# Scaling of the two feed-forward layers moved from VectorE to ScalarE and GpSimd, and from the residual to the gate

**Profile.** One profiled execution on the slowest core, in us unless ns is written; L12 is line 12 of the kernel. 1 busy time (PEld: TensorE's weight loads), 2 busy tenths in 40 slices (PEclk: granted clock), 3 DMA queues, 4 the chain that ended last, 5 costly groups with the idle time before them and its releaser, 6 DMA issues.

```text
span 1675.9 us, 30270 instructions
## 1 busy us (share of the span) xinstructions
PE 1652.3 (99%) x12006; PEld 1540.9 (92%) x12006; DVE 1237.3 (74%) x1894; ACT 934.3 (56%) x1138; POOL 237.0 (14%) x329
## 2 busy tenths in 40 slices
PE   8999999999999999999999999999999999999999
PEld 8899999999999999988888888999999888899987
DVE  6775467999998666666766767787799555769974
ACT  7875565545555555554554554786555357555542
POOL 0000000003757767301101000000000000000000
PEclk9999999999999999999999999999999999999999
DMA  8345244776555555777777776633555544345553
GB/s 303 129 158 190 103 179 139 227 235 216 186 177 189 189 189 189 270 238 241 237 243 237 240 244 220 232 127 126 184 198 198 190 163 151 126 152 202 202 186 116
DMA packets 73948, 323.40 MB, mean 193 GB/s; under 512 B 8679, under 2 KB 8935, under 8 KB 55888
## 3 DMA queue, kind: packets, MB, share of 16 engines
q1 hardware_dynamic: 58880, 285.18, 49.7%
q0 software_dynamic: 5568, 19.38, 3.8%
q10 hardware_dynamic: 9360, 16.92, 2.7%
HBM read 303.62 MB, written 17.83 MB: 192 GB/s over the span
## 4 chain that ended last, share of the span: by engine, by line
PE 82%; DVE 12%; ACT 4%; issue 1%; DMA 0%; SPq 0%; DVEq 0%; ACTq 0%
PE bank L598 13%; PE bank L599 13%; PE bank L600 13%; PE bank L980 7%; PE bank L979 7%; PE bank L981 7%; PE bank L932 5%; PE bank L935 5%; PE bank L936 5%; DVE lo_u L2261 3%; PE bank L944 2%; DVE wlo L1884 2%; DVE oh L2272 1%; ACT whi L1327 1%; DVE pos L2159 1%
## 5 line engine op out<-in xcount | busy, mean ns | idle before, releaser
L1561 ACT ACTIVATE hi_u<-raw_u 128x1024 fp32r<-128x1024 f32 x256 | 271.8, 1062 | 280.6 <-PE bank L979 165.1
L1884 DVE TENSOR_TENSOR wlo<-raw,whi 128x2048 fp32r<-128x2048 f32 x137 | 314.1, 2292 | 112.0 <-PE bank L598 84.8
L1327 ACT ACTIVATE whi<-raw 128x2048 fp32r<-128x2048 f32 x137 | 263.1, 1921 | 73.3 <-PE bank L598 70.5
L932 PE MATMUL bank<-xh,hi_u 128*128 128x256 f32 x1024 | 292.4, 286 | 1.3 <-DVE lo_u L2261 1.1
L2261 DVE TENSOR_TENSOR lo_u<-raw_u,hi_u 128x1024 fp32r<-128x1024 f32 x192 | 238.2, 1240 | 72.6 <-PE bank L932 63.3
L935 PE MATMUL bank<-xl,hi_u 128*128 128x256 f32 x1024 | 285.9, 279 | 0.0
L936 PE MATMUL bank<-xh,lo_u 128*128 128x256 f32 x1024 | 285.8, 279 | 0.0
L598 PE MATMUL bank<-nh,whi 128*128 128x256 f32 x904 | 251.7, 278 | 2.1 <-DVE wlo L1884 0.9
L600 PE MATMUL bank<-nh,wlo 128*128 128x256 f32 x904 | 250.3, 277 | 0.0
L599 PE MATMUL bank<-nl,whi 128*128 128x256 f32 x904 | 250.3, 277 | 0.0
L518 POOL TENSOR_SCALAR oh<-kept,sel_T 128x128 f32<-128x128 f32 x256 | 199.5, 795 | 253.8 <-ACT sel_T L1611 170.0
(11 more groups left out here) (410 smaller groups left out, 3355.2 us busy)
## 6 DMA issues: line engine op xcount, KB each, us to landing
raw<-in_weights SPq DMA_DIRECT2D x138, 1024.0 KB, 4.8
raw_u<-in_experts SPq DMA_DIRECT2D x256, 512.0 KB, 4.2
aside<-a_out ACTq DMA_DIRECT2D x64, 256.0 KB, 3.5
a_in<-aside POOLq DMA_DIRECT2D x64, 256.0 KB, 3.7
const<-in_const SPq DMA_DIRECT2D x1, 1409.0 KB, 8.8
const<-in_const POOLq DMA_DIRECT2D x1, 1409.0 KB, 6.1
h<-in_x SPq DMA_DIRECT2D x2, 512.0 KB, 4.8
raw<-in_weights SPq DMA_DIRECT2D x4, 256.0 KB, 6.1
```

The source lines that it names most:

```text
L932: mm = pe.matmul(out, w[0][:, kp], xh[:, k, :], start=(k == 0), stop=False)
L1327: a(A(whi[:, n % HIGH, :], raw[:, n % RAW, :], ACT.Copy), S("weights_hi"))
L1561: a(A(hi_u[:, u % HIGH_U, :], raw_u[:, u % RAW_U, :], ACT.Copy), S("unit_high"))
L1884: v(V.tensor_tensor(wlo[:, n % LOW, :], raw[:, n % RAW, :], whi[:, n % HIGH, :].bitcast(F32), ALU.subtract), S("weights_split"))
```

**Timings so far.**

- time, median of 3: 1678.11 us (1677.7 to 1680.47)
- profiled execution: 1677.7 us, span 1675.9 us, granted clock 0.999
- PE busy: 1652.3 us (99%)
- DVE busy: 1237.3 us (74%)
- ACT busy: 934.3 us (56%)
- POOL busy: 237.0 us (14%)
- chain that ended last: PE 82%, DVE 12%, ACT 4%
- up projections: 1187 to 1310 us and 1497 to 1620 us of the span

**Computes.**

```python
def conv_ffn(hn, w_up, conv_w, conv_b, w_down):
    s = hn.shape[1]
    u, v = jnp.split(hn @ w_up, 2, axis=-1)
    up = jnp.pad(u, ((0, 0), (CONV_WIDTH - 1, 0), (0, 0)))
    uc = conv_b + conv_w[0] * up[:, 0:s]
    for j in range(1, CONV_WIDTH):
        uc = uc + conv_w[j] * up[:, j:j + s]
    return (jax.nn.silu(uc) * v) @ w_down
...
        hn = rms_norm(h, ffn_norm_g[layer])
        h = h + conv_ffn(hn, ffn_w_up[layer], ffn_conv_w[layer], ffn_conv_b[layer], ffn_w_down[layer]).astype(h.dtype)
```

**Modification.** ScalarE copies u from PSUM to a new tile `u_raw`; GpSimd multiplies it by `spread` into `upad`, from where VectorE convolves as before. GpSimd also multiplies the silu by `spread` in place before VectorE multiplies it by v, so the down projection comes out scaled, and the residual is a plain add on VectorE instead of a multiply and add with `root`.

```diff
--- before.py
+++ after.py
@@ -412,6 +412,7 @@
         upad = f5("upad", 2, T + 2)
         fc = f5("fc", 2, T)
         fs = f5("fs", 2, T)
+        u_raw = f5("u_raw", 2, T)
         gated = f5("gated", 2, T)
 
         o6 = Area(ARENA2)
@@ -540,8 +541,33 @@
             pool.dma_start(const[:, :], t["const"][:, N_KEPT:]).then_inc(S("const_back"), 16)
             pool.dma_start(rows[:, :], t["rows"][0:N_ROWS].partition_broadcast(P)).then_inc(S("rows_back"), 16)
 
+            def scaled_ffn(layer):
+
+                pool.wait_ge(S("spread_made"), 1 + layer)
+
+                def u_part(m):
+                    s_ = m % 2
+                    pool.wait_ge(S("u_copied"), 22 * layer + m + 1)
+                    if m == 0:
+                        pool.wait_ge(S("u_pad"), layer + 1)
+                    if m >= 2 or layer:
+                        pool.wait_ge(S("u_sum"), 22 * layer + m - 1)
+                    pool.tensor_tensor(upad[:, s_, 2:T + 2], u_raw[:, s_, :], spread[:, :], ALU.mult).then_inc(S("u_scaled"), 1)
+
+                def gate_part(m):
+                    pool.wait_ge(S("u_silu"), 22 * layer + m + 1)
+                    pool.tensor_tensor(fs[:, m % 2, :], fs[:, m % 2, :], spread[:, :], ALU.mult).then_inc(S("silu_scaled"), 1)
+
+                for m in range(22):
+                    u_part(m)
+                    if m:
+                        gate_part(m - 1)
+                gate_part(21)
+
+            scaled_ffn(0)
             pool.wait_ge(S("odd_free"), 1)
             pool.dma_start(walpha[0:17, :], t["walpha"]).then_inc(S("walpha_loaded"), 16)
+            scaled_ffn(1)
 
 
         @block.tensor
@@ -1718,6 +1744,10 @@
                 point(SLOT_OF[up])
                 for m in range(22):
                     s = m % 2
+                    bank = full(up, m)
+                    if m >= 2 or layer:
+                        act.wait_ge(S("u_scaled"), 22 * layer + m - 1)
+                    a(A(u_raw[:, s, :], bank[:, 0:T], ACT.Copy), S("u_copied"))
                     point(SLOT_OF[up] + m + 1)
                     act.wait_ge(S("u_sum"), 22 * layer + m + 1)
                     if m >= 2:
@@ -1922,8 +1952,7 @@
                     for tb in range(TB):
                         bank = full(stage, 2 * half + tb)
                         piece = h[:, tb, half * 512:(half + 1) * 512]
-                        drain(V.scalar_tensor_tensor(out=piece, in0=bank[:, :], scalar=root[:, tb:tb + 1], in1=piece,
-                                                     op0=ALU.mult, op1=ALU.add), stage, 2 * half + tb)
+                        drain(V.tensor_tensor(piece, bank[:, :], piece, ALU.add), stage, 2 * half + tb)
 
             v(V.memset(ones[:, :], 1.0))
             v(V.memset(qkpad[:, :, 0:3], 0.0), S("conv_pad"))
@@ -2460,7 +2489,7 @@
 
                 def times(m):
 
-                    dve.wait_ge(S("u_silu"), 22 * layer + m + 1)
+                    dve.wait_ge(S("silu_scaled"), 22 * layer + m + 1)
                     drain(V.tensor_tensor(gated[:, m % 2, :], full(up, m)[:, T:2 * T], fs[:, m % 2, :], ALU.mult), up, m)
 
                 def low(m):
@@ -2477,8 +2506,8 @@
                         point(SLOT_OF[f"down{layer}"] + 1)
                     if m == 0:
                         take_spread(5 + 2 * layer, spread)
-
-                    v(V.tensor_tensor(upad[:, s_, 2:T + 2], full(up, m)[:, 0:T], spread[:, :], ALU.mult))
+                        signal("spread_made")
+                    dve.wait_ge(S("u_scaled"), 22 * layer + m + 1)
                     if m >= 2:
                         dve.wait_ge(S("u_silu"), 22 * layer + m - 1)
                     for j in range(3):
@@ -2499,14 +2528,13 @@
                 for i in range(2, 11):
                     point(SLOT_OF[f"down{layer}"] + i)
 
-            v(V.memset(upad[:, :, 0:2], 0.0))
+            v(V.memset(upad[:, :, 0:2], 0.0), S("u_pad"))
             ffn(0)
             for half in range(2):
                 for tb in range(TB):
                     bank = full("res3", 2 * half + tb)
                     piece = h[:, tb, half * 512:(half + 1) * 512]
-                    drain(V.scalar_tensor_tensor(out=piece, in0=bank[:, :], scalar=root[:, tb:tb + 1], in1=piece,
-                                                 op0=ALU.mult, op1=ALU.add), "res3", 2 * half + tb)
+                    drain(V.tensor_tensor(piece, bank[:, :], piece, ALU.add), "res3", 2 * half + tb)
                     if half and tb == 0:
                         norm_lo(6, 0)
 
```

**After the run.** Change in run time: +0.6%.

With the change the kernel takes 1688.5 us (median), before 1678.9 us in the same comparison: a ratio of 1.006 with a 95% interval of 1.005 to 1.007, 9.7 us slower. (One execution of 2260.7 us, at a mean granted clock of 0.68, is left out.) The profiled execution took 1689.5 us with a span of 1687.6 us.

What follows compares the result with a forecast made beforehand. The prediction took TensorE to bound both up projections, with the new copy and multiplies mostly hidden. Its sum was 1678.1 - 0.2 (residual adds) + 0.6 (first pairs), about 1678.5 us, range 1676.5 to 1691.

Steps and rivals of the forecast that it cites:

- the rival: Up projections: VectorE's two-operand SBUF reads hold GpSimd off; 5.9 us a pair, 13 us in all, 1691 us; slower overall 0.34.
- the likeliest case: Whole kernel: time within 0.2% of before, about 1678.5 us, chance 0.62.
- the strongest way to slower: Up projections: GpSimd held off while VectorE reads two SBUF operands; 0.3 us for each of 44 pairs, 13 us, 1691 us.
- That TensorE bounds the stage, and that taking 18.7 us from VectorE gains nothing: Up projections: TensorE sets the end at 5.6 us a pair; the 18.7 us taken from VectorE is off that path.
- the 0.06 us foreseen: Residual adds: each loses about 0.06 us as a plain add; the gain is about 0.2 us.
- The spare time per pair: Up projections: VectorE, busy 5.0 us of TensorE's 5.6 us a pair, has 0.6 us to spare.
- Hidden behind the split: Up projections: copy and GpSimd multiply of u end 1.3 to 1.7 us after TensorE's pair, covered by the 2.29 us split.
- the second of its two delays: In the slower case: the convolution delays GpSimd's second multiply, after the split delays the first by about a microsecond.
- The convolution covers the gate's multiply: Up projections: GpSimd's multiply for the gate has VectorE's convolution, 0.41 + 2 x 0.49 us, as cover.
- The first pair of a layer: Nothing covers GpSimd's multiply there; slack of about 1 us nearly does, adding 0 to 1 us in all.

**Why the prediction was right about the bound and wrong about what hides the new multiply.**

The forecast was 1678.5 us, no change, at 62%, with slower at 34% and a range of 1676.5 to 1691 us. The kernel took 1688.5 us against 1678.9, 0.6% slower. The range held it, but only because its upper end was set by the rival; the likeliest case did not happen, the one told as the strongest way to slower did in part.

**The cause.** In each pair of the up projections VectorE's order is weight split, convolution, gate, low half. Before, this loop took 5.19 us where nothing held it, less than TensorE's 5.44 us for a pair, and the split ended up waiting for TensorE. With the change VectorE is rid of the multiply of u, 0.49 us with its gaps, and gets two additions. First, 0.69 us of idle time: GpSimd's multiply of u, 0.74 us by itself, takes 2.37 us when it starts inside the 2.29 us weight split, and ends 0.59 us after the split, so that the convolution behind the split waits. Second, 0.34 us: GpSimd's multiply of the silu follows at once and stretches VectorE's first convolution step from 0.41 to 0.75 us. The loop is 2.29 + 0.69 + 0.76 + 1.01 + 0.42 + 0.43 us and some gaps, 5.73 us; TensorE, done in 5.44, waits for the weights. Of the last 20 of the 22 slots of an up projection, TensorE first waits at the fifth; these 20 take 113.8 us instead of 108.9 in each of the two layers, 9.7 us in all.

The runs bear this out. With the multiply of u alone moved to GpSimd, the wait of 0.69 us stayed, the loop was 5.38 us and the kernel took 1677.0 us against 1677.4 before. With the multiply of the silu alone moved, it stretched the split to 2.71 us, the loop was 5.61 us and the kernel took 1682.3 us, about half the loss. With the whole change, but the convolution put one pair later so that nothing waits for the held multiply, it took 1677.2 us. So moving the multiply of u costs nothing by itself, moving that of the silu costs 4.9 us by itself, and together they cost 9.7. One part of the cost of the silu's is not explained: in the profiled execution of that kernel TensorE's matmuls started 0.118 us apart instead of 0.113 for all of one up projection and half of the other, with no idle time and at the same granted clock.

**That TensorE bounds the stage, and that taking 18.7 us from VectorE gains nothing: right.** No run with less work on VectorE was measurably faster than before, not even the one that shortened nearly every split of the two up projections by a microsecond (1677.4 us). With the change itself TensorE no longer bounds the stage. The residual's plain add takes 0.69 us instead of 0.75, the 0.06 us foreseen; the forecast counted it for four adds, 0.2 us, but the last four start 1.38 us apart in both kernels, as TensorE gets done, so only the last one's 0.06 us counts.

**The spare time per pair: too large.** The forecast divided a stretch by the matmuls in it (937 in 110 us) and got 5.6 us a pair and 0.6 us to spare. But the last 8 us of that stretch belong to the down projection, whose matmuls are twice as large and start 0.23 us apart. Inside the up projection there are 885 in 100 us, 5.42 us for 48, and two splits that both wait for TensorE are 5.44 us apart. It also left out the gaps of 0.03 us between VectorE's instructions: 5.0 us of work made a loop of 5.19. So 0.25 us were to spare. What the loop gained, 0.69 + 0.34 - 0.49 = 0.54 us, is under 0.6 and over 0.25; by the forecast's own figures it would have cost nothing.

**"Hidden behind the split": this step failed.** The forecast let the copy and the multiply end 1.3 to 1.7 us after TensorE's pair, under cover of the 2.29 us split. The copy took 0.39 us and the multiply, where left alone, 0.74 us, even less than the 0.8 to 1.1 us estimated. But the cover was what stopped it: the two engines did not run side by side, and the multiply ended 2.9 us after the split had begun. The hint stood in the profile before, in GpSimd's 128x128 step that mostly took 0.60 us and at times 1.69, and that profile could have settled it: of the 256 steps 60 took over 1 us, and each of these began while a two-operand step of VectorE ran. Three such steps, 2.66 us in place of 1.8, and VectorE beside them:

```profile
399.74 2.66 POOL L518 TENSOR_SCALAR oh<-kept,sel_T 128x128 f32<-128x128 f32 x3
400.07 1.23 DVE L2261 TENSOR_TENSOR lo_u<-raw_u,hi_u 128x1024 fp32r<-128x1024 f32 x1 [0.18 <-PE bank L932]
```

The forecast gave this as the rival and priced it at 5.9 us a pair against 5.6, and 13 us in all. Measured were 5.73 against 5.44 and 9.7 us. That the size was near is in part luck: both periods were nearly 0.2 us too long, and the second of its two delays was not the one that happened. The convolution was to delay GpSimd's multiply of the silu; that multiply took its usual 0.73 us, and it was the convolution that got longer. The Trainium skill tells of such a hold, in GPSIMD Engine Reference, section Key points: GpSimd shares its SBUF interfaces with VectorE, with contention against VectorE instructions in a 2-port perf mode or with two SBUF inputs. The trace agrees for two inputs (2.37 against 0.74 us beside the split).

**"The convolution covers the gate's multiply": right as latency, not as cost.** VectorE waited for the scaled silu only once a layer, 0.69 us behind the last pair, but it paid for it in its own instructions: 0.34 us a pair in the convolution step, or 0.42 us in the split when only the silu's multiply was moved. The forecast had counted holds in one direction only, VectorE holding GpSimd.

**The first pair of a layer: right.** GpSimd's first multiply took 0.74 us, and VectorE reached the next split 0.4 us later than before; TensorE did not wait for that split, its first added wait came four slots later.

**What to carry to other kernels.**

Work given to GpSimd is not parallel to VectorE merely because it is on another engine: look at what VectorE runs at the moment of the handoff, and if that is one long SBUF step, count the end of that step plus the GpSimd work, and not the GpSimd work alone. If such a result must be handed back, place its consumer one stage later: here the holds then just fitted into the spare time of the loop (1677.2 us against 1677.4 before). And before moving work off an engine that is not the bound, take the bound's period from two starts that wait for it, or from a count that stays inside the stage, and the other engine's loop from two starts that wait for nothing (here 5.44 and 5.19 us): the difference is all that the new waits may use.

**What the runs showed of the hardware that was not expected.**

- GpSimd's 128x256 multiply, 0.74 us by itself, ended the same time after the VectorE step that held it in both cases seen: 0.59 us after a split of 2.29 us and also 0.59 us after one of 1.29 us. It started 0.52 and 0.29 us into them.
- The hold does not need two tensor operands: a tensor_scalar of 128x2048 float32 from one SBUF tensor took 1.29 us (the two-operand form 2.29) and held GpSimd all the same (1.59 us in place of 0.74). The Trainium skill, in VectorE: DVE Perf Modes, section What auto-detection actually checks, has a 2x mode on both ports for a single source with source and destination in SBUF; the 1.29 us would be in keeping with it, and with the contention named above, but no run here shows the mode itself.
- The hold works in both directions: a VectorE step that started while GpSimd's multiply ran was longer by 0.34 us (the 0.41 us convolution step, a tensor_scalar with one tensor operand) or by 0.42 us (the 2.29 us split).
- TensorE did the same run of 128x256 matmuls at two paces, 0.113 and 0.118 us from start to start, both at a granted clock of 1.00 (the level of 2.4 GHz) and without idle time. In the profiled executions of the kernel before, both up projections ran at 0.113 us. With only the silu's multiply moved, one ran at 0.118 us from its start and the other changed to it at a matmul at 1561.31 us that took 0.38 us instead of 0.28; with the convolution one pair later, the second ran at 0.118 us. The slower pace costs 4.2 us in the last 20 slots of an up projection (113.2 against 108.9). What decides between the two is not shown.
